# The last feed-forward of a two-layer encoder: split weights by token, or plain float32 by feature

## The chip, the cores and the metric

The kernel runs on the eight NeuronCores of one Trainium2 chip. Core c computes the 64 output frames of chunk c and reads no other core's results, so the cores run the same program on different columns. The metric is the device time of one execution in microseconds, that of the slowest core.

On each core TensorE (PE in the profile; PEld is its weight load), VectorE (DVE), ScalarE (ACT), GpSimd (POOL) and the queue engine SyncE (SP) run their own instruction lists and wait on each other by semaphores. SP issues every weight transfer.

## The reference

Two layers on 512 frames of 1024 features, behind 16 learned meta tokens. All of it is float32.

```python
for i in range(DEPTH):                                    # DEPTH = 2
    h_res = h_res + 0.5 * swiglu(rms_norm(h_res, ffn1_norm[i]), ffn1_w_in[i], ffn1_w_out[i])
    h = rms_norm(h_res, mix_norm[i])
    ...                                                   # convolution branch, attention branch, two gates
    h_res = h_res + merged @ w_out[i]
    h_res = h_res + 0.5 * swiglu(rms_norm(h_res, ffn2_norm[i]), ffn2_w_in[i], ffn2_w_out[i])
return h_res[:, N_META:]

def swiglu(h, w_in, w_out):                               # w_in 1024 x 5632, w_out 2816 x 1024
    gu = h @ w_in
    gate, up = gu[..., :D_FF], gu[..., D_FF:]
    return (jax.nn.silu(gate) * up) @ w_out
```

So the program holds four feed-forwards, numbered s = 0 to 3 below, and two mixers: s = 0, mixer 0, s = 1, s = 2, mixer 1, s = 3. The last one, s = 3, is what the change is about. Its weights are 33 MiB of float32 (22 MiB in, 11 MiB out), and each core needs all of them for its own 64 frames.

## The kernel before, in words

**Columns.** A core holds up to 208 tokens (two chunks before its own, its own, 16 meta tokens) with features on the 128 partitions and tokens as columns. The stages need fewer and fewer of them: 208 for s = 0, 144 for s = 1 and s = 2, 94 and 64 in mixer 1, and 64 for s = 3.

**Units and slots.** The work is a fixed list of units (`UNITS`), one weight transfer each, of 16 blocks of 128 x 128 (1024 KB) or 11 blocks (704 KB, half of the contraction of one output tile). Unit u goes into a slot of a ring: 10 slots in `wts`, and two more, `more_wts0` and `more_wts1`, which join the ring late, when `MORE_AFTER` says that the memory under them is free. SP issues the transfers in the order of the units; each waits until the slot's last user is through. For units that are split that is when the split is done (`lo_done`), for the others when TensorE has used them (`used`).

**Split units.** In s = 0, the "in" parts of s = 1 and s = 2, the "out" part of s = 0 and all of s = 3, float32 products are made from two numbers of type float32r each. ScalarE copies the weights to `whi` (`split_hi`, L570), VectorE puts the remainder into `wlo` (`split_lo`, L1163), and TensorE multiplies by both. There are three pairs of `whi` and `wlo`. `SPLIT_AT` says at which unit of ScalarE's and VectorE's lists a split stands: two units ahead of its use, for the first two units of s = 1 and s = 3 at the "merge" units, and for one unit of s = 2 (`SPLIT_LATE`) behind the residual of the last tile of s = 1.

**Plain units.** The "out" parts of s = 1 and s = 2 (`WHOLE`) and the units of the mixers use the weights as they arrive, in float32. In mixer 1 (`NARROW`) each 128 x 128 block goes as two halves of 64 columns (`HALVES`), one to partitions 0 to 63 of the result and one to 64 to 127.

**The last feed-forward (s = 3).** Here the operands change places: the 64 tokens, high and low part side by side (`xs`, 128 columns), are what TensorE loads, and the split weights stream past them in rows of 256 or 512 (`by_token`, L870). An "in" unit holds the gate and the up block of one tile of 128 hidden features; its result has tokens on the partitions, high part above low part. ScalarE copies it to `ev` (L586), TensorE adds the two parts and turns it back with the matrix `fold` (`fold_sums`, L880), VectorE scales it (L1207), ScalarE applies Silu (L630), GpSimd multiplies (L523), ScalarE and VectorE split the product into `hs` (L582, L1180). Eleven "last" units of 16 blocks then carry two rows of blocks of the second matrix each and add up in two banks, and four `fold_sums` and four VectorE instructions (L1382) end the program, each with a transfer of 64 KB to the output.

**Memory.** `whi` and `wlo` lie over the buffers of the convolution and the attention (`mix`), and may be written only when TensorE has finished the last "conv" unit of the mixer. `xs` and `more_wts1` lie over `xg`.

Of the kernel before, what the change touches and what calls it, by code (L numbers as in the profile page):

```python
# [32 lines left out]
ALU = mybir.AluOpType  # L33
# [48 lines left out]
NARROW = {(kind, DEPTH - 1) for kind in ("glu", "q", "gate", "att", "conv", "merge")}  # L82
HALVES = (slice(0, P // 2), slice(P // 2, P))
# [30 lines left out]
def list_units():  # L114
# [29 lines left out]
WHOLE = (1, 2)  # L144
SPLIT_INNER = [s for s in range(2 * DEPTH) if s not in WHOLE]
SPLIT_UNITS = [u for u, w in enumerate(UNITS) if w.kind in ("in", "out", "last") and not (w.kind == "out" and w.at in WHOLE)]
SPLIT_NORMS = [3 * l + n for l in range(DEPTH) for n in (0, 2)]
# [3 lines left out]
for _l in range(DEPTH):  # L151
    for _n in range(AHEAD):
        _u = UNIT_OF["in", 2 * _l + 1, 0, 0] + _n
        SPLIT_AT[UNIT_OF["merge", _l, _n, 0]] = SPLIT_AT.pop(_u - AHEAD)
SPLIT_LATE = (UNIT_OF["out", 1, KD - 1, 1],)
LAST0 = SPLIT_OF[UNIT_OF["in", LAST, 0, 0]]


MORE_AFTER = (UNIT_OF["out", LAST - 1, KD - 1, 1], UNIT_OF["gate", DEPTH - 1, KD - 1, 0])
# [23 lines left out]
for _u, _w in enumerate(UNITS):  # L183
    GROUP_OF[_u] = _n
    _n += not (_w.kind == "last" or _w.kind == "out" and _w.part == 0)


def list_banks():

    banks, before, last, turn = {}, {}, [-1] * WIDE_BANKS, 0  # L190
    for u, w in enumerate(UNITS):
        if w.at == LAST and w.kind in ("in", "last"):
            continue
        if w.kind == "in":
            if w.i == 0 and w.at % 2:
                turn = BANKS
            banks[u] = [(turn + t) % WIDE_BANKS for t in range(2)]
# [34 lines left out]
def build(nc, x, norm_gains, params, qk_gain, sinks, key_mask, token_mask, full, halves_w, out):  # L232
    ctx = ExitStack()
    with ctx:
# [11 lines left out]
        xs = sb("xs", [P, KD, 2 * CHUNK], F32R, for_last)  # L246
# [9 lines left out]
        hf, ev, fold = sb("hf", [P, 2, NT]), sb("ev", [P, 4, 2 * P]), sb("fold", [P, CHUNK])  # L256
        kmask = ev[:, 0:2, 0:KEYS]
# [22 lines left out]
        hs, ao, gates = sb("hs", [P, KF, 2 * CHUNK], F32R), sb("ao", [P, KD, WM]), sb("gates", [P, 2, KD, WM])  # L280
        more_wts.insert(0, sb("more_wts0", [P, BLOCKS, P]))

        sb("rest_of_hw", [P, 2 * KF * NT - KF * 2 * CHUNK - 3 * KD * WM - BLOCKS * P])


        mix, split = ExitStack(), ExitStack()
# [13 lines left out]
        split.close()  # L300

# [1246 lines left out]
```

## Time and profile before

| | |
|---|---|
| median of three runs | 833.79 us (832.92 to 926.35) |
| the profiled execution | 831.18 us, of which the slowest core's span is 829.6 us (the cores: 819.0 to 829.6) |
| PE busy | 773.6 us (93%), 7264 matmul records |
| DVE busy | 510.2 us (61%); its costliest group are the weight splits at L1163, 110 of 2194 ns, 240.9 us |
| ACT busy | 467.1 us (56%); the same 110 weights at L570, 201.6 us |
| weights from memory | 211.20 MB by SP's queue, mean 257 GB/s |

The span is core 2's. A page like this gives each engine's busy time over the whole program; the stages differ, so the stretches are read apart. In core 2's trace mixer 1 ends at about 738 us and the last feed-forward fills the rest. "issue" as the releaser of an engine's idle time means that the engine waited for nothing that the profile shows. One float32 matmul leaves two records (and two weight loads), one of float32r leaves one.

### The profile page before, as it was taken

How to read it: one execution, taken by the hardware profiler on the slowest of the kernel's cores; microseconds unless marked ns; L12 is line 12 of the kernel's file. 1: busy time of each engine (PE TensorE's matmuls, PEld its weight loads, DVE VectorE, ACT ScalarE, POOL GpSimd, SP SyncE). 2: the span in 40 equal slices, each digit the busy share in tenths (PEclk: the TensorE clock that was granted, in tenths of full speed). 3: DMA queues.
4: the chain of work that ended last, by engine and by line, in shares of the span. 5: the costliest groups of instructions: out<-in, count | busy, mean ns of one | idle time of the engine just before them, and what ended most of it. 6: DMA issues, size and time to landing. Idle time of an engine off the chain costs nothing.

```text
span 829.6 us, 21162 instructions; the slowest of 8 cores (819.0 to 829.6 us)
## 1 busy us (share of the span) xinstructions
PE 773.6 (93%) x7264; PEld 743.5 (90%) x7264; DVE 510.2 (61%) x983; ACT 467.1 (56%) x981; POOL 229.4 (28%) x411
## 2 busy tenths in 40 slices
PE   4999999999999989999999999999998786688997
PEld 4999999999988889999999999999998676678975
DVE  4888877633846943478772178882115554259996
ACT  5656555424777853376651166661015786269994
POOL 4111111212666650122110012111003545015760
PEclk9999999999999989999999999999999999899999
DMA  8999557966844437798655999754899969999991
GB/s 251 342 342 312 161 153 208 305 210 204 247 164 168 173 135 261 276 321 295 209 201 178 300 341 349 255 189 156 269 332 343 325 239 312 337 318 332 348 349 52
DMA packets 33905, 212.91 MB, mean 257 GB/s; under 512 B 5252, under 2 KB 5640, under 8 KB 12552
## 3 DMA queue, kind: packets, MB, share of 16 engines
q1 hardware_dynamic: 33352, 211.20, 77.1%
q8 instruction: 60, 0.98, 0.5%
q10 hardware_dynamic: 448, 0.36, 0.2%
q14 instruction: 45, 0.37, 0.2%
HBM read 210.92 MB, written 0.26 MB: 255 GB/s over the span
## 4 chain that ended last, share of the span: by engine, by line
PE 72%; issue 9%; ACT 9%; DVE 6%; POOL 1%; DMA 1%; ACTq 0%; DVEq 0%; SPq 0%; POOLq 0%
PE po L863 23%; PE po L906 13%; PE pscore L906 9%; PE po L908 6%; ACT whi L570 5%; PE ptr L906 4%; PE pscore L908 4%; PE pscore L863 4%; PE ptr L863 2%; PE ptr L908 2%; DVE pstat L1235 1%; POOL acc L485 1%; DVE wlo L1163 1%; ACT tapped L718 1%; PE po L971 1%
## 5 line engine op out<-in xcount | busy, mean ns | idle before, releaser
L1163 DVE TENSOR_TENSOR wlo<-wts,whi 128x2048 fp32r<-128x2048 f32 (+1 forms) x110 | 240.9, 2194 | 56.1 <-ACT whi L570 55.6
L570 ACT ACTIVATE whi<-wts 128x2048 fp32r<-128x2048 f32 (+1 forms) x110 | 201.6, 1834 | 59.5 <-PE po L863 32.7
L863 PE MATMUL po<-xg,wts 128*64 128x64 f32 (+4 forms) x1856 | 141.4, 261 | 7.4 <-issue 7.4
L906 PE MATMUL po<-xw,whi 128*128 128x288 f32 (+1 forms) x536 | 145.4, 352 | 2.5 <-DVE wlo L1172 2.3
L863 PEld LDWEIGHTS po<-xg,wts 128*64 128x64 f32 (+1 forms) x1856 | 136.9, 160 | 10.2 <-issue 8.3
L908 PE MATMUL po<-xw,wlo 128*128 128x144 f32 (+1 forms) x536 | 129.3, 241 | 0.0
L498 POOL TENSOR_TENSOR cv<-cv,tapped 128x174 f32<-128x174 f32 (+1 forms) x240 | 98.7, 447 | 94.4 <-ACT tapped L718 94.0
L906 PEld LDWEIGHTS po<-xw,whi 128*128 128x128 f32 x536 | 101.8, 190 | 3.4 <-issue 3.1
L908 PEld LDWEIGHTS po<-xw,wlo 128*128 128x128 f32 x536 | 103.4, 193 | 0.0
L906 PE MATMUL pscore<-xw,whi 128*128 128x288 f32 (+1 forms) x352 | 94.2, 348 | 1.8 <-DVE wlo L1163 1.3
L523 POOL TENSOR_TENSOR hf<-sg,gu 128x208 f32<-128x208 f32 (+1 forms) x44 | 56.2, 1278 | 116.2 <-ACT sg L630 116.2
L908 PE MATMUL pscore<-xw,wlo 128*128 128x144 f32 (+1 forms) x352 | 84.2, 239 | 0.0
L718 ACT ACTIVATE tapped<-ub,prm 128x174 f32<-128x174 f32 (+1 forms) x240 | 78.9, 387 | 5.4 <-POOL cv L498 2.5
L523 POOL TENSOR_TENSOR hp<-sg,gu 128x144 f32<-128x144 f32 x44 | 29.0, 658 | 146.7 <-ACT sg L630 146.7
L906 PEld LDWEIGHTS pscore<-xw,whi 128*128 128x128 f32 x352 | 66.2, 188 | 2.4 <-issue 2.2
L908 PEld LDWEIGHTS pscore<-xw,wlo 128*128 128x128 f32 x352 | 67.3, 191 | 0.0
L1235 DVE SCALAR_TENSOR_TENSOR pstat<-ub,prm,pstat 128x174 f32<-128x174 f32 (+1 forms) x232 | 61.6, 340 | 0.5 <-DVE pstat L1235 0.3
L485 POOL TENSOR_TENSOR acc<-acc,sq 128x144 f32<-128x144 f32 (+3 forms) x48 | 32.9, 684 | 104.3 <-ACT sq L597 100.9
L870 PE MATMUL pscore<-whi,xs 128*128 128x256 f32 x176 | 44.9, 292 | 4.6 <-DVE wlo L1163 2.0
L906 PE MATMUL ptr<-xw,whi 128*128 128x288 f32 (+1 forms) x168 | 45.9, 349 | 0.0
L766 ACT ACTIVATE low<-po 128x144 f32<-128x144 f32 (+1 forms) x67 | 18.1, 305 | 49.4 <-PE po L908 35.6
L870 PE MATMUL pscore<-wlo,xs 128*128 128x256 f32 x176 | 42.9, 281 | 0.0
(206 smaller groups left out, 1329.5 us busy)
## 6 DMA issues: line engine op xcount, KB each, us to landing
wts<-in_full SPq DMA_DIRECT2D x158, 1024.0 KB, 9.3
wts<-in_halves_w SPq DMA_DIRECT2D x48, 704.0 KB, 4.5
more_wts<-in_full SPq DMA_DIRECT2D x8, 1024.0 KB, 10.2
resid<-in_x SPq DMA_DIRECT2D x2, 416.0 KB, 5.2
wts<-in_full SPq DMA_DIRECT2D x2, 256.0 KB, 6.6
wts<-in_full SPq DMA_DIRECT2D x1, 512.0 KB, 8.7
prm<-in_params SPq DMA_DIRECT2D x1, 288.0 KB, 8.4
out<-resid SPq DMA_DIRECT2D x4, 64.0 KB, 1.7
```

The lines of the kernel that those rows point to most:

```text
L485: tt(acc[:, 0:w], first if m == 1 else acc[:, 0:w], tile, ALU.add).then_inc(acc_done, 1)
L498: tt(cv[:, j, 0:w], cv[:, j, 0:w], tapped[:, n % TAPPED, 0:w], ALU.add).then_inc(tap_added, 1)
L523: tt(dst, sg[:, n % 2, 0:w], gu[:, n % 2, 1, 0:w], ALU.mult).then_inc(h_done, 1)
L570: func(whi[:, s % SPLIT_SLOTS, 0:w.blocks, :], weights(u)[:, 0:w.blocks, :], ACT.Copy).then_inc(hi_done, 1)
L718: func(tapped[:, n % TAPPED, 0:w], src, ACT.Identity, scale=scale).then_inc(tap_scaled, 1)
L766: ins = func(low[:, t, 0:n], wide_bank(u, t)[:, n:2 * n], ACT.Copy)
L863: ins = mm(dst[f, :], weights(u)[:, b, f], operand[:, k, c], start=begin and n == 0, stop=last and n == len(blocks) - 1, skip_group_check= ...
L870: ins = mm(dst, operand[:, k, 0:P], cut(wt[:, s % SPLIT_SLOTS, :, :]), start=begin and part == 0, stop=last and part == 1, skip_group_chec ...
L906: mm(dst[:, 0:2 * c], whi[:, s, b, :], operand[:, k, 0:2 * c], start=begin, stop=False, skip_group_check=True)
L908: ins = mm(dst[:, 0:c], wlo[:, s, b, :], operand[:, k, 0:c], start=False, stop=last, skip_group_check=True)
L1163: tt(wlo[:, s, 0:n, :], weights(u)[:, 0:n, :], whi[:, s, 0:n, :].bitcast(F32), ALU.subtract)\
L1235: tap_step[j] = step(stt(partial, src, scale, partial, ALU.mult, ALU.add))
```

## The change

The last feed-forward is computed like the units of mixer 1: the weights are what TensorE loads, unsplit, in two halves of 64 columns, and the 64 tokens stream past them. Its "in" units (22) hold the gate blocks, then the up blocks; its second matrix comes as 16 units of 11 blocks. The split of `xs`, `hs` and of 33 units of weights goes, with `ev`, `fold` and the folds. Each "in" unit fills one of six banks, which VectorE scales into `gu`. The memory of `whi` and `wlo` becomes six more slots (`more_wts2` to `more_wts7`), which join the ring when the last "conv" unit of mixer 1 has been used. Two smaller things come with it: the split of one unit of s = 2 is no longer put behind the last residual of s = 1 (`SPLIT_LATE` is gone), and a table in `sb` moves. The diff, cut to its core:

```diff
+NARROW |= {(kind, 2 * DEPTH - 1) for kind in ("in", "out")}
...
     def feed_forward(s):
         for t in range(KF):
             add("in", s, t)
-        if s == LAST:
-            for i in range(KF // 2):
-                add("last", s, i)
-            return
         for m in range(KD):
             for part in range(2):
                 add("out", s, m, part, HALF)
...
+PLAIN_IN, PLAIN_OUT = (3,), (1, 2, 3)
...
-SPLIT_LATE = (UNIT_OF["out", 1, KD - 1, 1],)
...
-MORE_AFTER = (UNIT_OF["out", LAST - 1, KD - 1, 1], UNIT_OF["gate", DEPTH - 1, KD - 1, 0])
+MORE_AFTER = ((UNIT_OF["out", LAST - 1, KD - 1, 1], UNIT_OF["gate", DEPTH - 1, KD - 1, 0])
+              + (UNIT_OF["conv", DEPTH - 1, KD // 2 - 1, 0],) * (2 * SPLIT_SLOTS))
...
-        xs = sb("xs", [P, KD, 2 * CHUNK], F32R, for_last)
+        xs = sb("xs", [P, KD, CHUNK], at=for_last)
...
+        more_wts += [sb(f"more_wts{2 + n}", [P, BLOCKS, P], at=late) for n in range(2 * SPLIT_SLOTS)]
...
             for q in range(KD // 2):
-                sp.wait_ge(taken, group("last", LAST, 0) + q + 1)
+                sp.wait_ge(taken, GROUP_OF[UNIT_OF["out", LAST, 2 * q + 1, 1]] + 1)
...
-            def whole_unit(u, w):
-
+            def plain_unit(u, w):
+
+                dst, n = wide_bank(u, 0), width(STAGE_COLS[w.at])
                 if w.part == 0:
                     pe.wait_ge(taken, GROUP_BEFORE[u] + 1)
                 pe.wait_ge(w_in[SLOT_OF[u]], 16 * USE_OF[u])
+                if w.kind == "in":
+                    ...
+                    for t in range(2):
+                        ins = products(u, dst[:, t * n:(t + 1) * n], [(t * KD + k, k) for k in range(KD)],
+                                       lambda k: normed(norm_of(w), k, cols(STAGE_COLS[w.at])), before=x_there)
+                    ins.then_inc(used, 1)
+                    if w.i == 0:
+                        stat(("norm", norm_of(w)), n)
+                    return
...
-            def split_unit(u, w):
-
-                s, i = SPLIT_OF[u], w.i
-                pe.wait_ge(lo_done, s + 1)
-                ...
...
-                if u in SPLIT_AT and u not in SPLIT_LATE:
+                if u in SPLIT_AT:
                     split_lo(SPLIT_AT[u])
-                if kind == "in" and at < LAST:
+                if kind == "in" and at in PLAIN_IN:
+                    g = at * KF + i
+                    if i == 0:
+                        inverse(("norm", norm_of(w)), width(STAGE_COLS[at]))
+                    dve.wait_ge(used, u + 1)
+                    dve.wait_ge(h_done, g - 1)
+                    n = width(STAGE_COLS[at])
+                    tt(gu[:, g % 2, :, 0:n], wide_bank(u, 0)[:, 0:2 * n].rearrange("p (t n) -> p t n", t=2),
+                       twice(rms[:, cols(STAGE_COLS[at])]), ALU.mult).then_inc(taken, 1)
```

How the instructions move, at three places. **TensorE, from the end of mixer 1 (the "merge" units, operand `gates`) into s = 3**, before; each row is one or more matmuls, result <- operands, size, with what it waits for:

```order
L863 MATMUL po<-gates,more_wts 64x64 [waits taken,w_in11]
L863 MATMUL po<-gates,more_wts 64x64 x31
L870 MATMUL pscore<-whi,xs 128x256 [waits lo_done,x_ready]
L870 MATMUL pscore<-wlo,xs 128x256
L870 MATMUL pscore<-whi,xs 128x256 [waits x_ready]
L870 MATMUL pscore<-wlo,xs 128x256
```

and now, from the first unit's last matmul on (the first "in" unit is 32 rows of one matmul each, since each block waits for its tile of `xs`):

```order
L845 MATMUL pscore<-xs,wts 64x64
L929 MATMUL pstat<-acc,ones 128x64 [waits acc_done,std_done]
L845 MATMUL pscore<-xs,wts 64x64 [waits taken,w_in9]
L845 MATMUL pscore<-xs,wts 64x64 x31
L845 MATMUL ptr<-xs,wts 64x64 [waits taken,w_in0]
L845 MATMUL ptr<-xs,wts 64x64 x31
```

Each "in" unit was 16 matmuls of 256 columns that waited for a split, and four small ones in its fold; it is now 32 matmuls of 64 columns that wait for the transfer itself.

**SP, the transfers from the end of s = 2 on** (the first row is the first slot that joins), before:

```order
L455 DMA more_wts<-in_full 128x2048 [waits used] x2
L455 DMA wts<-in_full 128x2048 [waits used] x10
L455 DMA more_wts<-in_full 128x2048 [waits used] x2
L455 DMA wts<-in_full 128x2048 [waits lo_done] x10
L455 DMA more_wts<-in_full 128x2048 [waits lo_done] x2
L455 DMA wts<-in_full 128x2048 [waits lo_done] x9
```

and now:

```order
L458 DMA more_wts<-in_full 128x2048 [waits used] x2
L458 DMA wts<-in_full 128x2048 [waits used] x8
L458 DMA more_wts<-in_full 128x2048 [waits used] x6
L458 DMA wts<-in_full 128x2048 [waits used] x2
L458 DMA more_wts<-in_full 128x2048 [waits used] x2
L458 DMA wts<-in_full 128x2048 [waits used] x4
L458 DMA wts<-in_halves_w 128x1408 [waits used] x4
L458 DMA more_wts<-in_halves_w 128x1408 [waits used] x6
```

Six transfers that all wait for the same thing, the last "conv" unit, now stand in a row, and the last 16 transfers are of 704 KB.

**VectorE, from the last tile of s = 1 (`tmask` masks it) to the first unit of s = 2**, before:

```order
L1163 TENSOR_TENSOR wlo<-wts,whi 128x2048 [waits masked_done,hi_done]
L1188 SCALAR_TENSOR_TENSOR xw<-resid,norm_rows,xw 128x144 [waits x_hi]
L1349 SCALAR_TENSOR_TENSOR resid<-po,resid 128x144 [waits used]
L1358 TENSOR_TENSOR resid<-resid,tmask 128x48 [waits taken]
L1188 SCALAR_TENSOR_TENSOR xw<-resid,norm_rows,xw 128x144 [waits masked_done,x_hi]
L1163 TENSOR_TENSOR wlo<-wts,whi 128x2048 [waits hi_done] x2
```

and now:

```order
L1099 TENSOR_TENSOR wlo<-wts,whi 128x2048 [waits masked_done,hi_done]
L1124 SCALAR_TENSOR_TENSOR xw<-resid,norm_rows,xw 128x144 [waits x_hi]
L1099 TENSOR_TENSOR wlo<-wts,whi 128x2048 [waits hi_done]
L1292 SCALAR_TENSOR_TENSOR resid<-po,resid 128x144 [waits used]
L1303 TENSOR_TENSOR resid<-resid,tmask 128x48 [waits taken]
L1124 SCALAR_TENSOR_TENSOR xw<-resid,norm_rows,xw 128x144 [waits masked_done,x_hi]
```

One of the two splits behind the last residual now stands ahead of it; ScalarE's list changes in the same way.

## Rows read from the trace of the kernel before

**Rows 1.** Page: span of the profiled execution.

```profile
span 829.6 us, 21162 instructions; the slowest of 8 cores (819.0 to 829.6 us)
```

**Rows 2.** Windows, core 2: stretch, length, busy us by engine, PEclk, DMA share, GB/s.

```profile
core 2: us, PE busy (x) PEld busy (x) DVE busy (x) ACT busy (x) POOL busy (x), PEclk, DMA share, GB/s
...
727.00:736.00 9.00, 6.86 (x198) 6.41 (x197) 4.94 (x7) 4.59 (x6) 0.32 (x1) 0.98 0.93 321
...
738.00:774.00 36.00, 31.78 (x248) 30.02 (x247) 30.81 (x39) 34.39 (x57) 18.27 (x16) 1.00 1.00 331
774.00:809.00 35.00, 33.18 (x232) 29.86 (x231) 34.93 (x41) 33.62 (x50) 24.21 (x13) 1.00 1.00 346
...
810.00:811.00 1.00, 0.69 (x4) 0.25 (x2) 1.00 (x2) 0.45 (x2) 0.00 (x0) 1.00 0.57 229
```

**Rows 3.** Groups of VectorE, 738 to 830 us: count, busy us, mean ns.

```profile
L1163 DVE TENSOR_TENSOR wlo<-wts,whi 128x2048 fp32r<-128x2048 f32 x27 | 61.5, 2288 | 3.9 <-ACT whi L570 3.8
L1163 DVE TENSOR_TENSOR wlo<-more_wts,whi 128x2048 fp32r<-128x2048 f32 x4 | 9.1, 2285 | 0.0
```

**Rows 4.** Timeline of core 2, end of the program: start, length, engine, line, instruction.

```profile
808.43 13.45 DVE L1163 TENSOR_TENSOR wlo<-wts,whi 128x2048 fp32r<-128x2048 f32 x6
...
824.99 1.97 PE L880 MATMUL po<-fold,ev 128*128 128x64 f32 x16 [0.79 <-ACT ev L586]
...
827.07 0.29 DVE L1382 SCALAR_TENSOR_TENSOR resid<-po,resid 128x128 f32<-128x128 f32 x1 [0.15 <-PE po L880]
```

**Rows 5.** Timeline of TensorE, core 2, mixer 1: in brackets idle before, releaser.

```profile
643.35 2.55 PE L863 MATMUL po<-xg,wts 128*64 128x64 f32 x80 [3.22 <-issue]
...
650.09 0.80 PE L863 MATMUL po<-xg,more_wts 128*64 128x64 f32 x18 [2.79 <-issue]
...
697.51 1.21 PE L863 MATMUL po<-xg,more_wts 128*64 128x64 f32 x34 [2.52 <-issue]
...
717.25 3.89 PE L863 MATMUL po<-y,wts 128*64 128x64 f32 x126 [1.75 <-issue]
...
730.62 2.32 PE L863 MATMUL po<-gates,wts 128*64 128x64 f32 x66 [0.98 <-issue]
...
735.72 2.32 PE L863 MATMUL po<-gates,more_wts 128*64 128x64 f32 x68 [1.03 <-issue]
```

**Rows 6.** The same of core 3.

```profile
685.16 2.96 PE L863 MATMUL po<-xg,wts 128*64 128x64 f32 x95 [2.04 <-issue]
...
725.87 2.32 PE L863 MATMUL po<-gates,wts 128*64 128x64 f32 x66 [2.22 <-issue]
730.43 1.76 PE L863 MATMUL po<-gates,more_wts 128*64 128x64 f32 x49 [0.48 <-issue]
```

**Rows 7.** Groups of TensorE, the four "merge" units of mixer 1.

```profile
L863 PE MATMUL po<-gates,wts 128*64 128x64 f32 x128 | 4.8, 229 | 1.1 <-issue 1.0
L863 PE MATMUL po<-gates,more_wts 128*64 128x64 f32 x128 | 4.3, 223 | 1.0 <-issue 1.0
```

**Rows 8.** Page: queue of instruction transfers: count, MB, share.

```profile
q8 instruction: 60, 0.98, 0.5%
```

**Rows 9.** Weight transfers: count, KB, median us to landing; 640 to 650, 686 to 696 us, page.

```profile
wts<-in_full SPq DMA_DIRECT2D x2, 1024.0 KB, 12.6
...
wts<-in_full SPq DMA_DIRECT2D x3, 1024.0 KB, 8.7
...
wts<-in_halves_w SPq DMA_DIRECT2D x48, 704.0 KB, 4.5
```

**Rows 10.** Timeline of core 2, s = 1 to s = 2.

```profile
477.75 2.29 DVE L1163 TENSOR_TENSOR wlo<-wts,whi 128x2048 fp32r<-128x2048 f32 x1 [0.17 <-DVE resid L1358]
...
482.35 0.31 DVE L1349 SCALAR_TENSOR_TENSOR resid<-po,resid 128x144 f32<-128x144 f32 x1 [1.79 <-PE po L863]
...
485.60 4.49 DVE L1163 TENSOR_TENSOR wlo<-wts,whi 128x2048 fp32r<-128x2048 f32 x2 [1.65 <-ACT whi L570]
...
488.14 0.37 PE L906 MATMUL pscore<-xw,whi 128*128 128x288 f32 x1 [1.33 <-DVE wlo L1163]
```

More of the change, by code:

```diff
@@ L143 @@
 UNIT_OF = {(w.kind, w.at, w.i, w.part): u for u, w in enumerate(UNITS)}
[L144 to L147, printed above, removed]
+PLAIN_IN, PLAIN_OUT = (3,), (1, 2, 3)
+SPLIT_UNITS = [u for u, w in enumerate(UNITS) if (w.kind == "in" and w.at not in PLAIN_IN)
+               or (w.kind == "out" and w.at not in PLAIN_OUT)]
+SPLIT_NORMS = [n for s, n in enumerate((0, 2, 3, 5)) if s not in PLAIN_IN]
 SPLIT_OF = {u: s for s, u in enumerate(SPLIT_UNITS)}
 SPLIT_AT = {u - AHEAD: u for u in SPLIT_UNITS}
[L151 to L154, printed above, removed]
-SPLIT_LATE = (UNIT_OF["out", 1, KD - 1, 1],)
-LAST0 = SPLIT_OF[UNIT_OF["in", LAST, 0, 0]]
-MORE_AFTER = (UNIT_OF["out", LAST - 1, KD - 1, 1], UNIT_OF["gate", DEPTH - 1, KD - 1, 0])
+for _n in range(AHEAD):
+    SPLIT_AT[UNIT_OF["merge", 0, _n, 0]] = SPLIT_AT.pop(UNIT_OF["in", 1, 0, 0] + _n - AHEAD)
+MORE_AFTER = ((UNIT_OF["out", LAST - 1, KD - 1, 1], UNIT_OF["gate", DEPTH - 1, KD - 1, 0])
+              + (UNIT_OF["conv", DEPTH - 1, KD // 2 - 1, 0],) * (2 * SPLIT_SLOTS))
 MORE_FROM = [u + SLOTS + n + 1 for n, u in enumerate(MORE_AFTER)]
@@ L184 @@
     GROUP_OF[_u] = _n
-    _n += not (_w.kind == "last" or _w.kind == "out" and _w.part == 0)
+    _n += not (_w.kind == "out" and _w.part == 0)
 def list_banks():
@@ L196, in list_banks @@
                 turn = BANKS
-            banks[u] = [(turn + t) % WIDE_BANKS for t in range(2)]
+            banks[u] = [(turn + t) % WIDE_BANKS for t in range(1 if w.at in PLAIN_IN else 2)]
         elif w.kind == "out":
@@ L528, in _ @@
                 kind, at, i = w.kind, w.at, w.i
[L529 to L534 removed]
+                if kind == "in":
+                    if at in PLAIN_IN:
+                        gated(at, i)
+                    elif i >= 1:
                         gated(at, i - 1)
                 elif kind == "out":
[L537 removed]
+                    if i == 0 and w.part == 0 and at not in PLAIN_IN:
                         gated(at, KF - 1)
[L539 removed]
+                    if w.part and at < LAST:
                         n = next_norm(kind, at)
@@ L855, in _, with products @@
             mm = nc.tensor.matmul
-            def products(u, dst, blocks, operand, c, begin=True, last=True, before=None):
+            def products(u, dst, blocks, operand, begin=True, last=True, before=None):
                 for n, (b, k) in enumerate(blocks):
@@ L862, in products @@
                     for f in HALVES if (UNITS[u].kind, UNITS[u].at) in NARROW else (slice(0, P),):
[L863 removed]
+                        ins = mm(dst[f, :], weights(u)[:, b, f], operand(k), start=begin and n == 0,
                                  stop=last and n == len(blocks) - 1, skip_group_check=True)
                 return ins
[L867 to L882 removed]
             def wide_unit(u, w):
@@ L1467, in laid_out @@
     for w in UNITS:
-        l, i = (w.at // 2 if w.kind in ("in", "out", "last") else w.at), w.i
+        l, i = (w.at // 2 if w.kind in ("in", "out") else w.at), w.i
         ffn = f"ffn{w.at % 2 + 1}"
-        if w.kind == "in" and w.at == LAST:
-            gate_up = [block(f"{ffn}_w_in", l, 0, KD, c) for c in (i * P, FF + i * P)]
-            full.append(np.stack(gate_up, axis=2).reshape(P, BLOCKS, P))
-        elif w.kind == "in":
+        if w.kind == "in":
             full.append(pair(f"{ffn}_w_in", l, i * P, FF + i * P))
-        elif w.kind == "last":
-            full.append(np.concatenate([block(f"{ffn}_w_out", l, 2 * i + k, 1, m * P) for k in range(2)
-                                        for m in range(KD)], axis=1))
         elif w.kind == "out":
```

218 lines of the change are left out of this document (65 added, 153 removed).

## The prediction, made before the changed kernel was run

> **What bounds the kernel now.** I read the span [rows 1], then the windows of the last feed-forward, then the engines that are full there.
>
> From 738 us to 809 us VectorE is busy 65.7 of 71 us, ScalarE 68.0 and TensorE 65.0, and the transfers have a share of 1.00 at 331 and 346 GB/s [rows 2]. So four resources are full at once, and removing one load leaves three. VectorE's load is the splits: 31 in this stretch, 70.6 us [rows 3]. At the end they decide. The transfers die out inside the microsecond from 810 us (share 0.57), at about 810.6 us [rows 2]; but six splits still run from 808.43 to 821.88 us, and then TensorE, the folds, the last residual and the output fill the time to 829.6 us [rows 4]. The 19 us between the last landing and the end are what the change can win at most; before 810 us the transfers stand in the way, since both kernels move the same bytes in s = 3 (33 x 1.049 MB, or 22 x 1.049 and 16 x 0.721: 34.6 MB).
>
> The second thing to see is how mixer 1 runs matmuls of just the form that s = 3 is to have. The "merge" units are four times 32 matmuls and leave 256 records [rows 7], so 64 a unit, 2 per matmul. 126 of them take 3.89 us when nothing stops them, 30.9 ns each [rows 5]. But something does, with no releaser in the profile ("issue"): 2.52, 1.75 and 0.98 us ahead of three runs shown. From 697.51 to 730.62 us there are five such periods, 6.62 us each [rows 5]; in core 3 six from 685.16 to 725.87 us, 6.79 us each [rows 6]. A period holds 125 or so records, the middle of a unit as often as its start, so it is no wait for weights. Per record there are a matmul and a weight load; 250 instructions with some waits come to about 256 of 64 bytes, 16 KB, which is what one transfer of the instruction queue carries (0.98 MB in 60) [rows 8]. I read it so: TensorE executes one block of 16 KB while the next is fetched, and beside full weight queues the fetch takes 6.6 us. Where the queues have room it is shorter: in core 3 one period, as the share dips at about 730 us, is 4.56 us [rows 6]; in core 2 one is 5.10 us (730.62 to 735.72) while the share is 0.93 [rows 2, 5].
>
> The Trainium skill speaks against such a stall (Runtime: NRT & Kernel Launch, "Instruction fetch mechanics"): blocks of 16 KiB are fetched ahead, and the crossing is mostly hidden, as instructions leave more slowly than blocks arrive. The block's size agrees with this trace, the hiding doesn't: 2.52 us of a period of some 6.6 were idle. By the page the time would be that of the first rival below.
>
> **The change, part by part.**
>
> *Out:* 33 splits on two engines, the folds and the tail of six splits. None is on TensorE's path afterwards; it is gone with what waited for it.
>
> *In, on TensorE:* 22 units of 32 and 16 units of 22 matmuls, 1056, so 2112 records, 2 for the norm's sum, and 68 of the last "merge" units behind the boundary at 735.72 us [rows 5]: 2182 records from that boundary to the end of its work. Before, s = 3 had so few instructions that no fetch showed.
>
> *Transfers:* when the last "conv" unit is used, six slots come free at once, so that the dip (0.93 over 9 us, 0.6 us lost [rows 2]) fills up. I put the last landing at 810.0 us. The same filling takes away the short period: the boundary comes at 730.62 + 6.62 = 737.24 us in place of 735.72.
>
> *The sum.* Full queues last from 737.24 to 810.0 us. The last 16 transfers are of 704 KB, 11.5 MB, at 346 GB/s 33.3 us: from 776.7 us.
> - 737.24 to 776.7 us: 39.5 us at 6.62 are 5.97 periods, 746 records.
> - 776.7 to 810.0 us: no row shows a period beside full queues of 704 KB. If the fetch waits for a number of pieces, it shrinks with them, 6.62 x 704/1024 = 4.55 us; if not, 6.62. So 915 to 629 records. The landing times (4.5 us against 8.7 and 12.6 [rows 9]) lean to the shorter side, but belong to emptier queues; I take the middle, 5.6 us, 743 records.
> - Then 2182 - 1489 = 693 records are left with the queues empty: at 30.9 ns 21.4 us, to 831.4 us. The ends are 826.1 and 834.9 us. Whether an idle queue hides the fetch wholly no row shows; the period of 4.56 us [rows 6] bounds it: 0.7 us for each of 5.5 blocks, up to 3.9 us more. I take nothing, as 4.56 us was still beside a share above 0.9.
> - From TensorE's end to the end of the span it is now 829.6 - 826.96 = 2.64 us [rows 1, 4]: one VectorE instruction and the output. That stays: 834.0 us.
>
> *Between s = 1 and s = 2* one split moves ahead of the last residual. Now it runs from 485.60 us and TensorE idles 1.33 us for it [rows 10]. It would start behind the split that ends at 480.04 us and one short instruction (one of 144 columns takes 0.31 us), at about 480.35, and end at 482.64 us, where the residual now starts at 482.35 [rows 10]: that comes 0.3 us later, and 1.0 us is gained. Ends: nothing, if its weights are late, and 1.3 us. Everything behind is shifted, the transfers too, since they wait for slots there: 833.0 us.
>
> *At nothing:* per "in" unit one scaling, one Silu and one product, for which 3 us are there, and which today fit beside two splits; the output tiles' residuals, one per two units. TensorE may run six banks ahead of VectorE. If TensorE were faster than the transfers (3.1 us a unit), the cover would be the landing itself. The earlier `xs` gives nothing, TensorE is behind its fetches there. The six slots themselves give little: TensorE needs 64/125 of 6.62, 3.4 us a unit, the transfers 3.1, so that it never waits for them; without the slots the queue would only be full for less long.
>
> So the span goes from 829.6 to 833.0 us, +3.4 us, with ends of -2.2 (826.1 + 2.64 - 1.3) and +12 (834.9 + 2.64 + 4.5, for 6.5 blocks). The profiled execution took 831.18 us, 2.6 us under the median of 833.79; added to the median it is **837.2 us**, 0.4% slower. A comparison of this kernel tells about 2%, 16.7 us, from no change, so this is none.
>
> **Rivals.**
>
> *The fetches are hidden, the transfers bound (faster).* Without stalls 2182 records take 67.4 us, to 803.1 us, sooner than the last landing. Then the end is 810.0 + 44 records (1.4) + 2.64 - 1.0 = 813.0 us, a gain of 16.6 us: 817.2 us. For it: the short stalls (0.48 us in core 3) wherever the share dips [rows 6]; shorter pieces late in s = 3. Against it: every saturated period on two cores. Parts of it (periods of 5 us throughout) end near 824. Chance 0.13 between 817 and 830, of which 0.05 over 2%.
>
> *The deeper queue lengthens each fetch (slower).* Place: TensorE's instruction queue beside weights that are now up to 18 units ahead, not 12. If the fetch stands behind all that is queued, 6.62 us goes with the landing of 8.7 us [rows 9]; at 738 us 9.5 units have landed (24.6 MB, 23.5 units, come later [rows 2]), so 8.5 can be in flight, 26 us. The fetch would take 20 us: 3.6 periods before 810 us, 1727 records after it, and 865 us, +35, some 869 us. It decides (over 2%) from 8.6 us a period on, where 1120 records are left at 810 us. For it: nothing in s = 3 now would show a slow fetch. Against it: with a landing of 12.6 us the period was 6.74 us (643.35 to 650.09 [rows 5, 9]), with 8.7 us 6.62. Chance 0.14, from 846 to 869, 0.13 of it over 2%.
>
> On that second rival the Trainium skill (DMA: Bandwidth & Descriptors, "Queues, rings and completion order") has it that a transfer engine takes turns between its queues packet by packet; by it a deep queue delays a fetch no more than a shallow one, and the two periods agree.
>
> **Numbers.** Forecast 0.73 (830 to 846, likeliest 837.2); first rival 0.13; second 0.14. The range from 825 to 848 leaves out the lower half of the first rival and nearly all of the second. Faster by over 2%: 0.05; slower: 0.13; within: 0.82.
>
> **What would show it.** In TensorE's timeline of s = 3: stalls without releaser every 125 or so records, periods of 6.6 us until the 704 KB transfers begin at about 777 us, then 4.5 to 6.6, and none (runs at 31 ns a record) once the transfers end near 810 us, with some 700 records left. Transfers at full share without a dip from 727 us. The last product near 831 us, 2.6 us ahead of the end. VectorE and ScalarE mostly idle from 738 us. The forecast is wrong if TensorE waits for weights in s = 3 (first rival), if the periods pass 8 us, or if stalls of over half a microsecond go on after the last landing.

## The result, and the profile of the changed kernel

The changed kernel takes 840.52 to 842.31 us, the kernel before on the same chip 832.39 to 833.79 us: a ratio of **1.0102, 95% interval 1.0079 to 1.0125**. That is about 8.5 us slower, where 3.4 us were forecast. In some executions part of the cores runs some per cent longer at a lower granted clock; all times here and below are of the other executions, and where a run had none of those, spans of its faster cores stand instead.

The profiled execution took 842.31 us; its slowest core is core 4. First the page (span; busy time of an engine and its records; the queue of instruction transfers).

```profile
span 840.7 us, 23899 instructions; the slowest of 8 cores (835.1 to 840.7 us)
...
PE 772.9 (92%) x8832; PEld 750.9 (89%) x8832; DVE 435.8 (52%) x931; ACT 394.2 (47%) x892; POOL 196.4 (23%) x411
...
q8 instruction: 72, 1.18, 0.5%
```

Against [rows 1, 8] the span is 11.1 us longer, VectorE has lost 74 us of work, and 12 more blocks of instructions are fetched. The windows of [rows 2] again, with one of the dense end added:

```profile
core 4: us, PE busy (x) PEld busy (x) DVE busy (x) ACT busy (x) POOL busy (x), PEclk, DMA share, GB/s
727.00:736.00 9.00, 6.56 (x194) 6.12 (x191) 1.99 (x8) 0.81 (x4) 0.96 (x3) 0.98 0.99 330
738.00:774.00 36.00, 23.90 (x623) 23.21 (x623) 4.21 (x15) 5.63 (x15) 3.79 (x12) 0.85 1.00 338
774.00:809.00 35.00, 28.33 (x739) 27.91 (x740) 3.21 (x11) 2.82 (x11) 3.51 (x11) 0.75 0.95 322
815.00:825.00 10.00, 10.00 (x306) 10.00 (x304) 0.91 (x4) 0.26 (x1) 0.32 (x1) 0.81 0.05 11
```

VectorE and ScalarE are nearly idle from 738 us on, as forecast, and the dip of the transfers in 727 to 736 us (0.93) is gone. Two numbers are not as forecast: only 623 records pass in 738 to 774 us, where the forecast's period gives 680, and the dense end runs at a granted clock of 0.81, 32.7 ns a record (10.00 us / 306). TensorE's timeline shows how the records come (start, length, and in brackets the idle time ahead and what ended it):

```profile
737.93 3.56 PE L845 MATMUL po<-gates,more_wts 128*64 128x64 f32 x68 [3.23 <-issue]
...
752.31 1.23 PE L845 MATMUL ptr<-xs,wts 128*64 128x64 f32 x18 [3.40 <-issue]
...
766.36 2.72 PE L845 MATMUL pscore<-xs,wts 128*64 128x64 f32 x86 [2.90 <-issue]
...
773.97 1.03 PE L845 MATMUL ptr<-xs,more_wts 128*64 128x64 f32 x25 [3.73 <-issue]
...
788.26 4.58 PE L845 MATMUL pscore<-xs,more_wts 128*64 128x64 f32 x93 [3.04 <-issue]
...
794.93 1.23 PE L845 MATMUL ptr<-xs,wts 128*64 128x64 f32 x30 [0.94 <-issue]
...
811.19 1.43 PE L845 MATMUL ptr<-xs,wts 128*64 128x64 f32 x37 [1.41 <-issue]
812.45 2.31 PE L845 MATMUL po<-xs,wts 128*64 128x64 f32 x64
814.58 6.12 PE L845 MATMUL po<-hs,wts 128*64 128x64 f32 x176
...
835.17 3.13 PE L845 MATMUL po<-hs,wts 128*64 128x64 f32 x88
```

The boundary comes at 737.93 us, with the stall that the prediction put there (it had 737.24 us, or 736.24 with the microsecond gained earlier). From 752.31 to 788.26 us there are five periods of 7.19 us, in place of 6.62 [rows 5]; from 794.93 to 811.19 us three of 5.42 us. Behind 811.19 us there are no stalls, and 805 records (37 + 64 + 176 + 176 + four times 88) take 27.1 us.

The fetches themselves can be seen. In 738 to 774 us the instruction queue q8 of [rows 8] carries this on core 4 (packets, MB, share):

```profile
q8 instruction: 5, 0.08, 0.8%
```

These are five packets of 16 KB, one in each period, and each starts 2.3 us before a stall ends (2.2 to 3.1 us on the eight cores). So the stall is a wait for the next block of instructions. The longer part of a period is the time from the end of one stall to that packet: 3.8 to 5.4 us on the eight cores, 4.7 on average.

The weights' landing times (count, KB, median us; issues of 686 to 696, 740 to 760 and 780 to 800 us) say how deep the queue got:

```profile
wts<-in_full SPq DMA_DIRECT2D x3, 1024.0 KB, 8.6
...
wts<-in_full SPq DMA_DIRECT2D x4, 1024.0 KB, 22.8
...
more_wts<-in_halves_w SPq DMA_DIRECT2D x4, 704.0 KB, 10.8
```

Between s = 1 and s = 2 the prediction held. In the rows that answer to [rows 10] the moved split is through before the residual, and the second unit of s = 2 starts at 486.82 us in place of 488.14, no longer behind a split:

```profile
480.42 2.28 DVE L1099 TENSOR_TENSOR wlo<-wts,whi 128x2048 fp32r<-128x2048 f32 x1
...
482.62 0.29 DVE L1292 SCALAR_TENSOR_TENSOR resid<-po,resid 128x144 f32<-128x144 f32 x1
...
486.82 0.39 PE L871 MATMUL pscore<-xw,whi 128*128 128x288 f32 x1
```

Further on the gain isn't seen. The row of [rows 5] that starts at 730.62 us starts on core 4 at 730.63:

```profile
730.63 2.32 PE L845 MATMUL po<-gates,wts 128*64 128x64 f32 x66 [0.98 <-issue]
```

### The profile page after: what moved, and what is told of

It reads as the page before. It is cut to its first block, busy times and chain, and to the rows that moved or that the text cites. A ratio compares the mean times of both kernels' runs of the same rounds, so it can differ in the third digit from the quotient of the medians.

```text
span 840.7 us, 23899 instructions; the slowest of 8 cores (835.1 to 840.7 us)
## 1 busy us (share of the span) xinstructions
PE 772.9 (92%) x8832; PEld 750.9 (89%) x8832; DVE 435.8 (52%) x931; ACT 394.2 (47%) x892; POOL 196.4 (23%) x411
## 4 chain that ended last, share of the span: by engine, by line
PE 83%; issue 8%; DVE 3%; ACT 2%; POOL 1%; DMA 1%; ACTq 0%; DVEq 0%; SPq 0%; POOLq 0%
PE po L845 31%; PE po L871 13%; PE pscore L871 9%; PE pscore L845 7%; PE po L873 6%; PE ptr L871 4%; PE pscore L873 4%; PE ptr L845 3%; PE ptr L873 2%; POOL acc L488 1%; ACT tapped L715 1%; PE po L917 1%; DMA resid<-in_x 1%; PE pstat L929 1%; DVE pstat L1171 1%
## 5 line engine op out<-in xcount | busy, mean ns | idle before, releaser
L1099 DVE TENSOR_TENSOR wlo<-wts,whi 128x2048 fp32r<-128x2048 f32 (+1 forms) x81 | 174.9, 2160 | 49.6 <-ACT whi L571 49.2
L571 ACT ACTIVATE whi<-wts 128x2048 fp32r<-128x2048 f32 (+1 forms) x81 | 146.8, 1812 | 41.1 <-PE po L845 15.7
L627 ACT ACTIVATE sg<-gu 128x144 f32<-128x144 f32 (+2 forms) x88 | 28.2, 322 | 62.5 <-DVE gu L1267 60.2
L594 ACT ACTIVATE sq<-resid 128x144 f32<-128x144 f32 (+2 forms) x48 | 14.5, 319 | 80.4 <-DVE resid L1292 39.2
L873 PE MATMUL ptr<-xw,wlo 128*128 128x144 f32 (+1 forms) x168 | 40.3, 240 | 0.0
```

Source lines behind the costliest of these rows:

```text
L571: func(whi[:, s % SPLIT_SLOTS, 0:w.blocks, :], weights(u)[:, 0:w.blocks, :], ACT.Copy).then_inc(hi_done, 1)
L627: func(sg[:, n % 2, 0:w], gu[:, n % 2, 0, 0:w], ACT.Silu).then_inc(silu_done, 1)
L873: ins = mm(dst[:, 0:c], wlo[:, s, b, :], operand[:, k, 0:c], start=False, stop=last, skip_group_check=True)
L1099: tt(wlo[:, s, 0:n, :], weights(u)[:, 0:n, :], whi[:, s, 0:n, :].bitcast(F32), ALU.subtract)\
```

## The experiments

The theory after this reading: TensorE's instruction fetches lose against full weight queues, once per 126 records or so. The rivals: the stalls have another cause; the six slots make each fetch longer; the clock of 0.81 is what costs.

### Are the stalls the weights' bytes?

**The changed kernel with one block per transfer in s = 3**; all its matmuls there load that block.

```diff
+nb = 1 if w.kind in ("in", "out") and w.at == LAST else w.blocks
-sp.dma_start(weights(u)[:, 0:w.blocks, :], src)
+sp.dma_start(weights(u)[:, 0:nb, :], src[:, 0:nb, :])
```

> Leaves out 15 of 16 blocks (10 of 11) of every weight transfer of s = 3; TensorE's instructions are the same, all on the block that was loaded. If the stalls of s = 3 are instruction blocks fetched beside full weight queues: none above 0.7 us in s = 3, the 2112 records take 31 to 35 ns each, 65 to 74 us, and the span ends at 803 to 815 us (time 805 to 817). If TensorE stalls for its own reasons (its sequencer, the clock), whatever the queues carry: periods near 7 us stay, and the span stays near 840 us.

795.82 us. Core 2, windows as above:

```profile
738.00:774.00 36.00, 35.01 (x1143) 34.53 (x1140) 5.11 (x18) 4.36 (x17) 5.46 (x17) 1.00 0.11 32
```

1143 records in 36 us, where the changed kernel's core 4 had 623, and a longest idle time of 0.43 us at a fetch. The instructions and their order are the same. So the stalls come from the weights in the queues. The instruction queue now carries, in the same 36 us:

```profile
q8 instruction: 9, 0.15, 1.5%
```

Where a small idle time shows at a fetch (16 places on the eight cores, 0.48 us at most), the packet starts 1.0 to 1.7 us after TensorE went on, not 3.8 to 5.4. Here the Trainium skill (Runtime: NRT & Kernel Launch, "Instruction fetch mechanics") holds: with idle queues the crossing into the next block is mostly hidden. In the changed kernel, beside full ones, it isn't (stalls of 0.6 to 3.7 us).

**The changed kernel with whole 128 x 128 blocks in s = 3**, so half as many matmuls:

```diff
-NARROW |= {(kind, 2 * DEPTH - 1) for kind in ("in", "out")}
```

> s = 3 without the two halves: each block is one matmul on 128 columns, half the instructions. If fetching bounds s = 3: a block of instructions now lasts twice as many columns, no stall shows; but a record of 128 loaded columns took 123 ns in the folds (16 in 1.97 us), so 1056 records take some 130 us and the span ends near 870 us. If the loads of 128 columns overlap with the matmuls before them and only the fetch counts: about 7.2 us per 126 records again, 60 us, then bound by the transfers, 815 us.

Cores 0 to 3 have spans of 854.9 to 860.8 us. Core 1:

```profile
738.00:774.00 36.00, 36.00 (x325) 36.00 (x324) 3.46 (x11) 5.34 (x13) 3.15 (x10) 1.00 1.00 339
```

No stall is left beside the same full queues, since a block of instructions now lasts 14 us (126 records of 36.00 us / 325 = 110.8 ns). But a record takes 3.6 times as long as a narrow one of 30.9 ns, and TensorE is the bound by itself to the end.

### Does it matter how the bytes are cut?

**Each transfer as two, then as four**, of half and a quarter of the blocks:

```diff
-sp.dma_start(weights(u)[:, 0:w.blocks, :], src)
+cuts = [w.blocks * n // PIECES for n in range(PIECES + 1)]
+for a, z in zip(cuts, cuts[1:]):
+    sp.dma_start(weights(u)[:, a:z, :], src[:, a:z, :])
```

> The changed kernel with every weight transfer issued as two transfers of half the blocks each; nothing else differs, the same bytes stand in the queue. Theory A (a stalled fetch waits for the rows or pieces that stand queued in front of it, so that half as large pieces halve the wait): the distance between the starts of PE's batches in 738 to 788 us falls from 7.2 to 4 to 5.5 us, fewer records are left when the transfers end, span 820 to 830 us. Theory B (it waits its turn against the bytes of the whole queue, or against the sum of the transfers in flight): the distance stays 7.0 to 7.5 us and the time within 1% of the changed kernel's 842 us. If twice as many packets stand in the queues and each costs the fetch a turn, it lengthens: over 8 us and over 850 us.

> The same with four transfers of a quarter of the blocks. Theory A: the distance goes to 3.9 us (126 records at 31 ns, no stall left) and the span towards 815 to 822 us. Theory B: 7.0 to 7.5 us still, within 1% of 842 us.

842.76 us with two, 845.75 and 847.29 us with four. As a mean of the eight cores 644 and 669 records pass in 738 to 774 us, 640 in the changed kernel. Theory A, which here says that a fetch waits for a number of pieces, is false. Four pieces only slow the weights themselves (310 GB/s there, a mean of eight cores, against 337).

### What do the six slots do?

**The changed kernel with the twelve slots of before:**

```diff
 MORE_AFTER = ((UNIT_OF["out", LAST - 1, KD - 1, 1], UNIT_OF["gate", DEPTH - 1, KD - 1, 0])
-              + (UNIT_OF["conv", DEPTH - 1, KD // 2 - 1, 0],) * (2 * SPLIT_SLOTS))
+              + ())
```

> The change without its six slots: twelve, as before. If the fetch only minds whether the queues are busy: periods of 6.6 to 7.3 us while the share is 1.00, shorter ones earlier than with 18 slots, since SP waits for TensorE sooner; span 830 to 841 us. If the deep queue lengthens each fetch: periods fall below 6.6 us throughout and the span falls by 5 us or more, below 835. If the slots are worth their memory: over 845 us.

834.10 and 837.14 us (before on that chip: 830.77 and 832.41). Core 4:

```profile
738.00:774.00 36.00, 24.20 (x712) 23.54 (x714) 3.67 (x12) 5.34 (x15) 3.79 (x12) 0.95 1.00 335
774.00:809.00 35.00, 25.30 (x807) 24.67 (x805) 3.43 (x12) 3.08 (x12) 3.83 (x12) 1.00 0.83 273
```

Without the slots more records pass at the same share. The slots, which the prediction put at little, seem to cost some 4 us: the means of these runs differ by 4.0 us from before, where the changed kernel was 8.5 us slower (two runs of this one, on another chip). Why is what the next runs ask. First the obvious reason, **fewer transfers in flight**:

```diff
+if w.kind in ("in", "last") and w.at == LAST:      # in the three later runs: ("in", "out")
+    sp.wait_ge(w_in[SLOT_OF[u - N]], 16 * USE_OF[u - N])
```

With N = 2 and 1 for the 1 MB transfers alone (theory A now says that what stands in the queue lengthens a fetch):

> The changed kernel with its 18 slots, but each weight transfer of the last feed-forward is issued only once the one two before it has landed, so that at most two are in flight. Theory A (what lengthens a fetch is how much stands in the queue: 7.2 us between batches at landings near 20 us with the slots, 6.3 at 7 to 9 us without them): the distance falls to 5.5 to 6.2 us at landings near 6 us, fewer than 760 records left when the transfers end, span 830 to 835 us. Theory B (not the depth but the stage, or what the slots let other queues do): the distance stays at 7.0 to 7.4 us and the time at 840 to 843 us. If two in flight don't keep the transfer engines full, their share falls below 0.9 in 738 to 774 us, the transfers end later than 812 us, and the distance falls all the same.

> The same with one transfer in flight. The transfer engines then idle between a landing and the next issue, about 2 of 5 us, so that a fetch finds them free in every gap. Theory A: distance 4 to 5 us, stalls mostly gone; transfers end 820 to 850 us, since 26 units at 4.5 to 5 us each follow the boundary less those already queued; time 830 to 860 us, bound by transfers. Theory B: the distance stays 7 us and the time is the worst of both, over 850 us.

Two in flight: 842.13 us. Six cores (0 to 3, 6 and 7) have a mean of 704 records in 738 to 774 us at a share of 0.90 to 0.95, but 612 in 774 to 809 us, where the 704 KB transfers were not limited and landed after 6 to 25 us. One in flight: the same six cores, 860.6 to 870.4 us, have a share near 0.55 and 0 to 5 us of stalls in 738 to 790 us (14 to 19 in the changed kernel), but the weights come until 855 to 866 us. So an idle queue lets the fetches through, and the wait for bytes costs more. This looked like theory A, so the limit went on **all transfers of s = 3**, N = 2:

> As the run with two transfers in flight, but the limit now holds for every weight transfer of the last feed-forward; there it held for the 1 MB transfers alone, and the 704 KB ones were queued as fast as slots came free, landing after 11 to 22 us. Theory A (what stands in the queue lengthens a fetch): about 700 to 750 records in 738 to 774 us as there, but 780 to 830 in 774 to 809 us where that run had 556 to 660; time 832 to 836 us, equal to the run without the six slots. Theory B (the depth matters only for the 1 MB transfers, or the late stretch was slow for another reason): still 550 to 670 records in 774 to 809 us and 840 to 843 us. If the two 704 KB transfers in flight don't keep the engines full, the share falls towards 0.85, the transfers end 3 to 6 us later than 812 us, and the time is still 832 to 837 us, since TensorE has work left.

840.26 to 843.08 us, no better. Core 3:

```profile
738.00:774.00 36.00, 25.40 (x696) 24.73 (x697) 4.50 (x16) 5.89 (x16) 4.03 (x13) 0.91 0.91 303
774.00:809.00 35.00, 25.07 (x772) 24.57 (x770) 3.51 (x12) 3.08 (x12) 3.75 (x13) 0.95 0.79 266
809.00:825.00 16.00, 11.32 (x350) 10.85 (x346) 0.96 (x4) 0.26 (x1) 0.44 (x2) 1.00 0.76 254
```

The limit leaves the engines partly dry, so the transfers last past 820 us and the stalls with them. Whether the number in flight matters at a *full* share was still open. **N = 3 and 5**:

> The changed kernel with its 18 slots and at most three weight transfers of the last feed-forward in flight, so that they land after about 9 us, as in the run without the six slots (7.5 to 8.9 us), and the transfer engines stay full. Theory A (what stands in the queue lengthens a fetch): as many records as in that run, 710 to 740 in 738 to 774 us at a share of 0.97 or more, and 834 to 838 us. Theory B (it is not what is in flight; two in flight did better only where the transfer engines ran dry): 630 to 660 records at that share, as in the changed kernel, and 840 to 843 us.

> The same with five in flight, landings near 15 us. Theory A: between the two, 660 to 700 records in 738 to 774 us, 837 to 841 us. Theory B: 630 to 660 records, 840 to 843 us.

838.98 to 841.03 us with three in flight, 837.95 us with five. Core 7 with three:

```profile
738.00:774.00 36.00, 22.75 (x621) 21.96 (x621) 4.30 (x15) 5.63 (x15) 3.79 (x12) 0.91 1.00 337
...
more_wts<-in_full SPq DMA_DIRECT2D x4, 1024.0 KB, 9.2
```

The landing fell from 22.8 to 9.2 us and the records stayed: 642 with three in flight, 630 with five, 640 without a limit (means of eight cores). From three in flight on, what stands in the queue makes no difference, and theory A fails there. This fits the Trainium skill (DMA: Bandwidth & Descriptors, "Queues, rings and completion order"), by which a transfer engine takes turns between its queues packet by packet. Why the fetch still waits 4.7 to 4.8 us for its packet no run shows.

So what else did the six slots change? They changed **whom a transfer waits for**. With twelve slots it waits until TensorE is done with the unit twelve before it. The test keeps the 18 slots and their memory and sets that lead alone, 12 and then 9:

```diff
+if w.kind in ("in", "out") and w.at == LAST:
+    sp.wait_ge(used, u - 11)          # u - 8 for a lead of nine
```

> The changed kernel with its 18 slots, but a weight transfer of the last feed-forward is issued only once TensorE is done with the unit twelve before it: the schedule of the run without the six slots, with their memory still in use. Theory C (what counts is that transfers wait for TensorE: while it stalls on a fetch, no slot comes free, the queue runs low and the fetch gets through; a limit by landings, 3 or 5 in flight, never runs low): 700 to 745 records in 738 to 774 us and 834 to 838 us, as without the slots. Theory D (it is the slots' memory or their place that slows the fetches): 630 to 660 records and 839 to 843 us.

> The same with nine units of lead. Theory C: the queue runs low more often: 740 to 850 records in 738 to 774 us at a share of 0.9 to 0.97; transfers end later, 820 to 828 us, and the time is 832 to 838 us. Theory D: 630 to 660 records, or the time over 840 us.

834.86 to 838.63 us and 834.49 to 837.29 us; to before 1.0076 (1.0038 to 1.0115) and 1.0075 (1.0048 to 1.0102). Core 6, lead of twelve:

```profile
738.00:774.00 36.00, 25.86 (x737) 25.37 (x734) 4.06 (x13) 5.63 (x15) 3.82 (x12) 0.88 0.98 329
...
SPq L458 <- PE po L847: 15.3, 6, 4.4
...
wts<-in_full SPq DMA_DIRECT2D x4, 1024.0 KB, 8.4
```

Side by side, records as means of the eight cores (of six for the run marked *), share in brackets, GB/s in the first stretch:

| kernel | 738 to 774 us | GB/s | 774 to 809 us | time, us | before, same chip |
|---|---|---|---|---|---|
| changed | 640 (0.99) | 337 | 718 (0.93) | 840.52 to 842.31 | 832.39 to 833.79 |
| five in flight | 630 (1.00) | 341 | 740 (0.91) | 837.95 | 828.04 to 831.92 |
| three in flight | 642 (0.99) | 340 | 706 (0.89) | 838.98 to 841.03 | 828.04 to 831.92 |
| two in flight, 1 MB only * | 704 (0.93) | 310 | 612 (0.98) | 842.13 | 829.26 to 833.20 |
| two in flight, all | 686 (0.92) | 304 | 764 (0.84) | 840.26 to 843.08 | 829.48 to 834.68 |
| twelve slots | 725 (0.99) | 330 | 802 (0.84) | 834.10 to 837.14 | 830.77 to 832.41 |
| 18 slots, lead of 12 | 726 (0.99) | 328 | 792 (0.86) | 834.86 to 838.63 | 827.08 to 834.24 |
| 18 slots, lead of 9 | 729 (0.99) | 332 | 762 (0.88) | 834.49 to 837.29 | 827.08 to 834.24 |

Lead and slots give the same records, and a landing of 8 to 9 us gives 642 or 726 of them, by whom the transfer waits for. Theory D (the slots' memory) is false. Theory C fits: while TensorE stalls on a fetch it frees no slot, so with a short lead the queue is low when it goes on, and the next fetch gets through sooner. A share of 0.99 over 36 us hides this, but the issue and landing times in the traces show it. At the end of a stall, when TensorE goes on and the next fetch begins, these are the weight transfers in flight and the time to the fetch's packet (means of the eight cores, of six for *; periods that begin in 737 to 768 us):

| kernel | in flight at the end of a stall | 2 us later | to the packet, us |
|---|---|---|---|
| changed | 6.9 | 7.1 | 4.7 |
| five in flight | 5.0 | 5.0 | 4.8 |
| three in flight | 2.9 | 3.0 | 4.8 |
| two in flight, 1 MB only * | 2.0 | 1.8 | 4.3 |
| two in flight, all | 2.0 | 1.9 | 4.4 |
| twelve slots | 2.0 | 2.8 | 3.9 |
| 18 slots, lead of 12 | 2.0 | 2.9 | 4.0 |
| 18 slots, lead of 9 | 2.1 | 2.9 | 4.0 |

So the shorter lead does leave the queue low just when a fetch begins, and below three in flight the fetch is served sooner. Why a steady two in flight give 4.4 us and not 4.0 stays open. One place with a long and a short stall, with twelve slots, core 3 (two starts of TensorE behind stalls, and between them two slices of 1.5 us):

```profile
763.00 1.55 PE L845 MATMUL ptr<-xs,wts 128*64 128x64 f32 x25 [2.63 <-issue]
...
765.00:766.50 1.50, 1.50 (x42) 1.50 (x40) 0.02 (x1) 0.26 (x1) 0.32 (x1) 0.68 0.84 268
766.50:768.00 1.50, 1.50 (x59) 1.50 (x56) 0.29 (x1) 0.26 (x1) 0.00 (x0) 1.00 0.90 257
...
768.83 2.84 PE L845 MATMUL po<-xs,more_wts 128*64 128x64 f32 x90 [0.61 <-issue]
```

Behind a stall of 2.63 us the rate falls to 268 and 257 GB/s, and the next stall is 0.61 us. Not every shorter period has such a dip in the rate: with the lead of twelve, core 6 has periods of 6.2 and 6.1 us at 321 and 328 GB/s. The nine-unit lead didn't give the 740 to 850 records expected: its queue was no lower than with twelve. In time the leads seem worth about 2 to 5 us, but those runs stood on another chip and the intervals overlap, so the gain in time isn't shown.

### Is it the clock?

**s = 3's operand multiplied by zero**, the same instructions and bytes, in two runs:

```diff
-ts(normed(n, m, c), resid[:, m, c], gain(n, m), None, ALU.mult)
+ts(normed(n, m, c), resid[:, m, c], 0.0 if n == 3 * DEPTH - 1 else gain(n, m), None, ALU.mult)
```

> The tiles of xs are multiplied by 0.0, so that all products of s = 3 are zeros (its share of the output is left out); times and instructions are the same. If the granted clock of 0.81 at the end of s = 3 comes from what the array computes: 1.00 there, records at 31 ns in place of 35, about 805 records at the end, 3 us earlier, span 836 to 838 us. If it comes from the stalls or from the number of instructions: 0.81 again and 840 us.

> The changed kernel again with the last feed-forward's operand multiplied by zero, for a time of it (its first runs had none that could be compared). Theory (the granted clock of 0.81 in 795 to 838 us is a limit that the data's switching sets, and it costs 2 to 4 us): clock 1.00 in that stretch, distances between batches as in the changed kernel (7.0 to 7.2 us), time 837 to 840 us. If the clock costs nothing: 842 us.

In the first, cores 0 to 3 have spans of 831.4 to 837.0 us; the second took 839.55 to 841.40 us, 1.0113 (1.005 to 1.0176) of before. Core 2:

```profile
815.00:825.00 10.00, 10.00 (x326) 9.88 (x324) 0.67 (x3) 0.00 (x0) 0.00 (x0) 1.00 0.05 11
```

The granted clock there is 1.00 on all eight cores and a record takes about 29.4 ns (mean of 340 in 10 us) in place of 32.7. In time it is nothing that can be told. The theory that the data sets the clock isn't shown either: with three and with five in flight the data was the real one, and the clock in 815 to 825 us was 1.00 on all cores and 0.96 to 1.00. What sets it is open. It is not what makes the kernel slow: with it at 1.00 these runs still take 837.95 to 841.40 us.

### A version without the instructions

If fetches beside full queues are the price, few instructions are the cure. **The last feed-forward in plain float32 without splits, but with the tokens as what TensorE loads**, as before, and the weights streaming past unsplit; even k into partitions 0 to 63, odd k into 64 to 127; the folds of before stay. With the six slots, and with twelve:

```diff
-def by_token(dst, operand, k, s, cut, begin, last):
-    for part, wt in enumerate((whi, wlo)):
-        ins = mm(dst, operand[:, k, 0:P], cut(wt[:, s % SPLIT_SLOTS, :, :]), ...)
-    return ins
+def by_token(dst, operand, k, wt, begin, last):
+    return mm(dst[HALVES[k % 2], :], operand[:, k, :], wt, ...)
```

> The last feed-forward in plain float32 without splits, but with tokens as the stationary operand and the weights streaming past 256 columns at a time, even k into partitions 0 to 63 and odd k into 64 to 127; the folds of before stay, and the six slots are there. So few instructions that a fetch of instructions is needed once in many units. Theory (the narrow matmuls' instruction count against full weight queues is what costs; neither the missing splits nor the slots): no stalls in s=3, transfers as early as in the changed kernel (last landing 806 to 812 us); from the last landing 1.7 to 3.5 us of matmuls and 6 us of fold and output: span 815 to 822 us, 1 to 2% faster than before. If the two halves of the array don't run side by side, a unit takes 3.5 us on TensorE with 0.5 for the fold against about 3.0 us of transfer: 835 to 850 us. Rival (the loss is the six slots' deeper queue): 840 us again.

> The same without the six slots. Where no instruction is fetched against a full queue the depth of the queue should make no difference to TensorE: within 0.5% of the run with the slots, and 3 to 8 us later at most if the shallower queue runs dry at the change of stages. Where the rival holds that the slots themselves cost 7 us, this one is 7 us faster than the run with them.

819.94 and 825.44 us with the slots, 819.67 and 821.26 without (before on that chip: 829.08 to 832.36; without the slots **0.9874 of it, 95% interval 0.982 to 0.9927**). Core 2 of the first, span 816.4 us:

```profile
738.00:774.00 36.00, 35.69 (x292) 22.79 (x290) 4.34 (x14) 10.56 (x31) 4.46 (x14) 1.00 0.99 344
...
744.29 1.95 PE L868 MATMUL pscore<-wts,xs 128*64 128x256 f32 x16
746.17 0.66 PE L876 MATMUL po<-fold,ev 128*128 128x64 f32 x4
746.76 1.95 PE L868 MATMUL pscore<-wts,xs 128*64 128x256 f32 x16
...
811.78 1.97 PE L876 MATMUL po<-fold,ev 128*128 128x64 f32 x16 [0.80 <-ACT ev L588]
```

A unit takes 2.47 us (744.29 to 746.76) with 20 records, where the changed kernel has 64; no stall shows, the transfers are done at about 807 us, and the span ends 9 us later. The slots make no difference that shows where nothing is fetched often. This is 1.3% faster than the kernel before, where the changed kernel is 1.0% slower.

## Why the forecast was wrong, step by step

*Right:* what bounds; that removing the splits and their tail would be paid for by instruction fetches; the form of the timeline (stalls every 126 records or so, and none on core 4 once the queues are empty; on cores 2, 3 and 5 one more, of 0.5 to 1.6 us, ends up to 4 us behind the last landing); the full queue from 727 us; the late boundary; the gain between s = 1 and s = 2 at its own place (1.0 us forecast; 488.14 to 486.82, of which 0.06 is shift). The sign was right: slower. The tail, forecast 2.64 us, was 2.4 us (838.30 to 840.7).

*Wrong in size.* The spans of the two profiled executions differ by 11.1 us, 7.7 more than the forecast 3.4; the times differ by 8.5, 5.1 more, as the profiled execution of before was a short one. The 7.7 us on core 4:
- **The period (the sum's first two terms) failed.** 6.62 us was carried over from mixer 1, where transfers had a lead of twelve units. With 18 it is 7.19 us, and goes on to 788 us, past the 776.7 us from which 704 KB pieces were to shorten it. Pieces don't shorten it; the later 5.42 us come with the lower share. Over the eight cores a fetch's packet comes every 6.7 us in mixer 1 of the kernel before (684 to 728 us), so core 2 was a little short; every 7.1 us in 738 to 774 us of the changed kernel; and every 6.3 us there with a lead of twelve. 805 records were left, not 693: 112 x 30.9 ns = 3.5 us.
- **The dense end (the sum's third term) failed.** 805 records took 27.1 us, 33.7 ns each, not 30.9: 2.2 us in this execution, at the clock of 0.81. The runs at 1.00 show that it isn't needed for the loss.
- The stretch of full queues ended at 811.19 us, where 810.0 less the 1.0 gained earlier was forecast: 2.2 us. The gain of 1.0 between s = 1 and s = 2, which was taken off for everything behind it, no longer shows at 730 us. And the last landing was read too early: for the kernel before it was put at 810.6 us, but the last weights landed at 812.5 us on core 2; here, on core 4, they landed at 814.3 us. How the 2.2 us divide is open. The tail gives back 0.2 us.

*Wrong in reason.* "The six slots themselves give little" is the sentence that failed. They do give TensorE nothing to wait for less, as it said; but "the queue would only be full for less long" missed that the shorter lead ties the queue to TensorE, so that it is low when a fetch begins: 2.0 transfers in flight then and 726 records when only the lead is set back, against 6.9 and 640. The second rival had the sign of this, not the mechanism: the landing went to 22.8 us and the period to 7.19, not 20, and between three, five and seven in flight it didn't move. The first rival (fetches hidden, transfers bound, 817.2 us) was false for this kernel, but is what the token version reached, at 819.7 us.

## What to carry to other kernels

Count instructions, not only work, where weights stream at full rate: beside full queues 256 of TensorE's instructions had to last some 7 us or it stalled, so 64-column matmuls (31 ns a record) lost more here than the splits they replaced gave back. With the operand of fewer columns as what is loaded and the long one streaming, the same work was faster than both kernels. More slots are no gain in themselves for a consumer that never waits for data; they can take away a pause that something else was living on.

## What was not expected of the hardware

A fetch of 16 KB lasted about 7 us beside full queues whether the weights stood in pieces of 1 MB or 512 KB, with 3, 5 or more transfers in flight. Of this 4.7 us passed before its packet started, and 2.4 us from there to TensorE's next matmul. What shortened it was a queue that ran low: 4.0 us to the packet with two in flight where a fetch began, 1.0 to 1.7 us with hardly any weights. TensorE loading plain float32 tokens streamed 8 matmuls of 256 columns (16 records) in 1.95 us and 2 of 512 columns (4 records) in 0.86 us with two halves of the result's partitions in turn. The clock of the same dense matmuls was 0.81 on all cores in one profile and 1.00 in others with the same data; why stays open.
